# Two-layer decoder trunk on eight cores: measured durations in the ordering, the last tile's tail by halves, early matmuls on constants, two tiles' norms ahead of the second mixer

## The diff under test

Assumed durations, semaphore delays and the landing time of a DMA in the simulation get other values, and one PSUM bank's worth is kept for the next operation that takes banks. Fourteen matmuls on constants are recorded behind the first modulation vectors. Tiles 1 and 0 of mixer 1 are both normed in its `pre`, each from one load in pieces of 512 KB, with tile 1's result in weight slot 9; the weight slots of feed-forward 1 are renumbered for it. For the last tile, `tail` takes the place of `ff2(t, 1)` and `final_norm`: the first 256 tokens go through product, norm and store, and then the other 256.

```diff
-    SEM_LAT = 0.12
+    SLACK = 0.3
+    TAIL = {"pe": 0.0, "act": 0.09, "dve": 0.085, "pool": 0.0, "sp": 0.0}
+    SEEN = {("pe", "pe"): 0.0, ("pe", "act"): 0.15, ("pe", "dve"): 0.11, ("act", "act"): 0.17, ("dve", "dve"): 0.17,
+            ("act", "dve"): 0.1, ("dve", "act"): 0.1, ("act", "pe"): 0.145 + SLACK, ("dve", "pe"): 0.145 + SLACK}
+    SEM_LAT = 0.15
+    LANDS = {"pool": 5.0, "sp": 4.0}
...
-                if q == "pe" and len(ops[i].take) > nfree:
-                    continue
+                if q == "pe" and len(ops[i].take) > nfree - (len(ops[takers[-1]].take) if takers and takers[-1] != i else 0):
+                    if ops[i].take:
+                        continue
...
-                end = dma_free[q] + 2.0
+                end = dma_free[q] + self.LANDS[q]
             else:
                 end = start + o.cost
-                free[q] = end
+                free[q] = end - min(self.TAIL[q], 0.5 * o.cost)
...
-                P.op("pe", fT, [Kb[u], b_small], [bank[BT]], 0.4)
+                P.op("pe", fT, [Kb[u], b_small], [bank[BT]], 0.223)
...
-                P.op("pe", fU, [kdTb[u]] + vb, [bank[BU[0]], bank[BU[1]]], 0.8)
+                P.op("pe", fU, [kdTb[u]] + vb, [bank[BU[0]], bank[BU[1]]], 0.36)
...
+            bkw = next_main()
+            def fw(e):
+                ins = None
+                for k in range(14):
+                    ins = mm(e, ps[:, bkw, :], ones128[:], consts[:, C_CMASK:C_CMASK + 256].bitcast(BF16), True, True, True)
+                return ins
+            P.op("pe", fw, [b_consts, b_small, b_mod[0][1]], [bank[bkw]], 6.0)
...
+                def tail(t):
+                    xa = xas[t % 2]
+                    w = TT // 2
...
+                    for th in range(2):
+                        cut = slice(th * w, th * w + w)
...
+                        for c in range(8):
...
+                                for fl in range(16):
+                                    ins = mm(e, ps[:, bk, 0:w], w2[4 + fl // 4][:, fl % 4, c * 128:(c + 1) * 128],
+                                             hid[fl][:, cut], fl == 0, fl == 15)
...
+                            stt(xa[:, c, cut], ps[:, bk, 0:w], mod(l, 5, c), xa[:, c, cut], ALU.mult, ALU.add,
+                                [bank[bk], xh[c], b_mod[l][5]], [xh[c]], 0.42)
...
+                        act(fiv[:, cut], ps[:, bk, 0:w], AF.Ln, [bank[bk], b_small], [ih], 0.45, T_EXP, epsc[:, 0:1])
+                        act(fiv[:, cut], fiv[:, cut], AF.Exp, [ih], [ih], 0.4, T_EXP, scale=-0.5)
+                        for q in range(4):
+                            for c in (2 * q, 2 * q + 1):
+                                stt(xa[:, c, cut], xa[:, c, cut], vc(V_FING, c), fiv[:, cut], ALU.mult, ALU.mult,
+                                    [xh[c], ih, b_vcol], [xh[c]], 0.42)
+                            dma("sp", out_d[t, :, 2 * q:2 * q + 2, cut], xa[:, 2 * q:2 * q + 2, cut], xh[2 * q:2 * q + 2],
+                                [Buf("o")], ssem[th][q], 1 << 18)
...
-                h1, hb1 = R.take("m1h1", [128, 8, TT], BF16, 8)
+                h1, hb1 = Region(9 * SLOT).take("m1h1", [128, 8, TT], BF16, 8)
+                R = Region(168 * KB)
...
                 def pre():
                     P.key_shift = -300
-                    n1a(0)
-                    n1i(0)
-                    n1b(0)
+                    for t in (1, 0):
+                        h, hb = hs[t], hbs[t]
+                        for q in range(4):
+                            dma("sp", xr[:, 2 * q:2 * q + 2, :], xs_d[t, :, 2 * q:2 * q + 2, :],
+                                xsb[t][2 * q:2 * q + 2], xrb[2 * q:2 * q + 2], xls[q], 1 << 19)
+                        for c in range(8):
+                            act(h[:, c, :], xr[:, c, :], AF.Square, [xrb[c]], [hb[c]])
+                        bk = next_main()
+                        group8(bk, lambda k: onesD[:], lambda k: h[:, k, :], [b_small] + hb)
+                        norm_inv(bk, invB, b_inv)
+                        for c in range(8):
+                            tb = c % 2
+                            tt(tmp[:, tb, :], xr[:, c, :], invB, ALU.mult, [xrb[c], b_inv], [tmpb[tb]])
+                            act(h[:, c, :], tmp[:, tb, :], AF.Identity, [tmpb[tb], b_mod[1][0], b_s1[1][0]], [hb[c]], 0.8,
+                                bias=mod(1, 0, c), scale=scol(1, 0, c))
...
-                    n1a(1)
                     v_rs()
-                    n1i(1)
                     v_ln()
-                    n1b(1)
...
-            f1 = ffn(1, True, [2, 7, 8, 9, 6, 0, 12, 13], [10, 11, 4, 5, 15, 1, 3, 14])
+            f1 = ffn(1, True, [2, 7, 8, 10, 6, 0, 12, 13], [11, 4, 5, 9, 15, 1, 3, 14])
```

More of the change, by code:

```diff
@@ L137, in op @@
                 if x.w is not None:
-                    assert b.w is not None and x.w < b.w, (b.name, x.name)
+                    assert b.w is not None and x.w <= b.w, (b.name, x.name)
                     preds.add(x.w)
@@ L200, in schedule @@
         left = len(ops)
+        takers = sorted((o.i for o in ops if o.take), key=lambda i: -ops[i].key)
         while left:
@@ L216, in schedule @@
             if q == "pe":
+                while takers and ops[takers[-1]].end is not None:
+                    takers.pop()
                 nfree = sum(1 for b in range(self.NBANK) if not bheld[b] and bfree[b] <= t + 1e-9)
@@ L267, in schedule @@
                         po = ops[p]
-                        lat = 0.0 if (po.q == x.q and x.q == "pe") else self.SEM_LAT
+                        lat = 0.1 if po.dsem is not None else self.SEEN.get((po.q, x.q), self.SEM_LAT)
                         if po.end + lat > r:
@@ L429, in mm, with act @@
                 return e.matmul(out, lhsT, rhs, start=start, stop=stop, skip_group_check=skip)
-            def act(out, in_, func, reads, writes, cost=0.6, table=None, bias=None, scale=1.0):
+            def act(out, in_, func, reads, writes, cost=0.61, table=None, bias=None, scale=1.0):
                 if bias is None:
@@ L460, in next_main, with group8 @@
                 return P.bank()
-            def group8(bk, lhs, rhs, reads, n=8, start=True, stop=True, cost=1.73):
+            def group8(bk, lhs, rhs, reads, n=8, start=True, stop=True, cost=1.727):
                 pairs = [(lhs(k), rhs(k)) for k in range(n)]
@@ L546, in f @@
                     return ins
-                P.op("pe", f, [b, b_sil], [bank[bk]], 0.55)
+                P.op("pe", f, [b, b_sil], [bank[bk]], 0.379)
                 col = l * 48 + pc * 2
@@ L638, in norm_b @@
                     tt(tmp[:, tb, :], xr[:, s, :], invB, ALU.mult, [xrb[s], b_inv], [tmpb[tb]])
-                    act(h[:, c, :], tmp[:, tb, :], AF.Identity, [tmpb[tb], b_mod[l][sh], b_s1[l][which]], [hb[c]], 0.75,
+                    act(h[:, c, :], tmp[:, tb, :], AF.Identity, [tmpb[tb], b_mod[l][sh], b_s1[l][which]], [hb[c]], 0.8,
                         bias=mod(l, sh, c), scale=scol(l, which, c))
@@ L741, in fS @@
                     return ins
-                P.op("pe", fS, [Kb[u], Qb[2 * u]], [bank[BSC]], 0.8)
+                P.op("pe", fS, [Kb[u], Qb[2 * u]], [bank[BSC]], 0.233)
                 tt(scT[:, u, :].rearrange("p (g t) -> p g t", t=128), ps[:, BSC, :].rearrange("p (g t) -> p g t", t=128),
@@ L765, in fI @@
                     return ins
-                P.op("pe", fI, [scTb[u]] + vb, [bank[BO]], 0.4)
+                P.op("pe", fI, [scTb[u]] + vb, [bank[BO]], 0.223)
                 act(Sb[:, u * 8, :], Sc[:, j, :], AF.Copy, [Scb[j]], [Sbb[u * 8]], 0.28)
@@ L786, in fX @@
                         return ins
-                    P.op("pe", fX, [Qb[2 * u], Qb[2 * u + 1]] + Sbb[u * 8 + part * 4:u * 8 + part * 4 + 4], [bank[BO]], 0.4)
+                    P.op("pe", fX, [Qb[2 * u], Qb[2 * u + 1]] + Sbb[u * 8 + part * 4:u * 8 + part * 4 + 4], [bank[BO]], 0.117)
                 act(osq, ps[:, BO, :], AF.Square, [bank[BO]], [osqb])
                 BZ = next_main()
-                P.op("pe", lambda e: mm(e, ps[:, BZ, :], ones128[:], osq, True, True), [osqb, b_small], [bank[BZ]], 0.25)
+                P.op("pe", lambda e: mm(e, ps[:, BZ, :], ones128[:], osq, True, True), [osqb, b_small], [bank[BZ]], 0.216)
                 act(invo, ps[:, BZ, :], AF.Ln, [bank[BZ], b_small], [invob], 0.7, T_EXP, epsc[:, 0:1])
@@ L803, in m0_conv @@
                 bk = m0_proj(t, WH, j, [avb])
-                act(z[:, 0:2], hal[:, j, 0:2], AF.Copy, [halb[j]], [zb], 0.22)
+                act(z[:, 0:2], hal[:, j, 0:2], AF.Copy, [halb[j]], [zb], 0.19)
                 tt(z[:, 2:TT + 2], ps[:, bk, :], av, ALU.mult, [bank[bk], avb], [zb])
-                act(acc[:, r, :], z[:, 2:TT + 2], AF.Identity, [zb, b_vcol], [accb[r]], 0.75, bias=vc(V_CONVB, j),
+                act(acc[:, r, :], z[:, 2:TT + 2], AF.Identity, [zb, b_vcol], [accb[r]], 0.8, bias=vc(V_CONVB, j),
                     scale=vc(V_CONVW, 8 + j))
-                act(hal[:, j, 0:2], z[:, TT:TT + 2], AF.Copy, [zb], [halb[j]], 0.22)
```

(51 more changed lines are left out.)

## What the kernel has to compute

```python
for layer in range(2):
    sh1, sc1, g1, sh2, sc2, g2 = ada_modulation(c, ada_w[layer], ada_b[layer])   # silu(c) @ w + b
    h = rmsnorm(x, norm_mix_g[layer]) * (1.0 + sc1) + sh1
    if layer == 0:
        p = h @ w_in0                                   # seven parts of 512 columns
        y = concat(short_conv_mixer(...), hgrn2_mixer(...)) @ w_out0
    else:
        z = gelu(h @ w_in1 + b_in1)
        y = spatial_gating_mixer(z, ...) @ w_out1       # chunks of 128 positions
    x = x + g1 * y
    h = rmsnorm(x, norm_ffn_g[layer]) * (1.0 + sc2) + sh2
    x = x + g2 * (square(relu(h @ w_ff1[layer])) @ w_ff2[layer])
return rmsnorm(x, final_g)
```

## Where the time went without the edit

| what | value |
|---|---|
| time, median of 3 runs | 2879.95 us (2876.72 to 2883.79) |
| profiled execution, its own time | 2877.11 us |
| its span on the slowest core (core 5) | 2875.6 us |
| spans of the eight cores | 2845.4 to 2875.6 us |
| TensorE (PE) busy | 2748.3 us, 96% of the span |
| VectorE (DVE), ScalarE (ACT) busy | 1393.5 us, 1276.9 us |
| mean granted TensorE clock, core 5 | 0.984 |

### Profiler output for the unedited kernel

How to read it: one execution, slowest core, us unless ns; L and a number is a source line. 1 busy time by engine, 2 the same in 40 slices (tenths; PEclk the granted TensorE clock), 3 DMA queues, 4 the chain that set the end, 5 groups by cost and what they waited for, 6 DMA issues and landing times.

```text
span 2875.6 us, 40978 instructions; the slowest of 8 cores (2845.4 to 2875.6 us)
## 1 busy us (share of the span) xinstructions
PE 2748.3 (96%) x14271; PEld 1270.3 (44%) x14271; DVE 1393.5 (48%) x2567; ACT 1276.9 (44%) x2023; POOL 80.1 (3%) x99
## 2 busy tenths in 40 slices
PE   3989999989999999999998999998999999999998
PEld 1444444444444444444444444443444444444443
DVE  1778888784323323233232776763435335345343
ACT  3767777783313313223232776743324324224232
POOL 1000000000000000000000000000000000000000
PEclk7999999999999999999999999999999999999999
DMA  9864444389614034043058566669011011011000
GB/s 179 148 148 126 130 131 132 118 158 177 124 26 88 27 62 88 8 81 81 4 118 162 166 196 189 180 174 198 1 59 59 1 59 59 1 59 59 1 30 30
DMA packets 174603, 275.88 MB, mean 96 GB/s; under 512 B 11456, under 2 KB 84928, under 8 KB 174400
## 3 DMA queue, kind: packets, MB, share of 16 engines
q1 hardware_dynamic: 89936, 198.81, 22.0%
q0 software_dynamic: 84464, 74.45, 18.4%
HBM read 280.56 MB, written 67.11 MB: 121 GB/s over the span
## 4 chain that ended last, share of the span: by engine, by line
PE 84%; DMA 7%; DVE 3%; issue 3%; ACT 3%; SPq 0%; DVEq 0%; ACTq 0%; POOLq 0%
PE ps L429 84%; DMA sb_arena<-ada_w 3%; DMA sb_arena<-xs 3%; ACT sb_arena L433 2%; DVE sb_arena L442 1%; DVE sb_arena L439 1%; DMA xs<-sb_arena 1%; ACT sb_arena L435 1%; DMA sb_arena<-w_in 1%; ACT L339 0%; SPq L453 0%; PE ps L725 0%; DVE sb_arena L693 0%; DVE sb_arena L1121 0%; DVEq L337 0%
## 5 line engine op out<-in xcount | busy, mean ns | idle before, releaser
L429 PE MATMUL ps<-sb_arena 128*128 128x512 bf16 (+3 forms) x13185 | 2691.1, 366 | 42.5 <-ACT sb_arena L433 9.3
L429 PEld LDWEIGHTS ps<-sb_arena 128*128 128x128 bf16 (+1 forms) x13185 | 1222.2, 98 | 1478.7 <-issue 91.7
L439 DVE TENSOR_TENSOR sb_arena<-sb_arena 128x512 bf16<-128x512 bf16 (+3 forms) x1224 | 659.3, 550 | 799.5 <-ACT sb_arena L433 743.9
L433 ACT ACTIVATE sb_arena<-ps 128x512 bf16<-128x512 f32 (+2 forms) x705 | 413.3, 597 | 1122.4 <-PE ps L429 1076.6
L442 DVE SCALAR_TENSOR_TENSOR sb_arena<-ps,sb_modc,sb_arena 128x512 f32<-128x512 f32 x384 | 287.4, 749 | 507.3 <-PE ps L429 457.9
L433 ACT ACTIVATE sb_arena<-sb_arena 128x512 f32<-128x512 f32 (+4 forms) x720 | 383.2, 564 | 252.8 <-DVE sb_arena L442 87.5
L435 ACT ACTIVATE sb_arena<-sb_arena,sb_modc,sb_s1c 128x512 bf16<-128x512 f32 x256 | 201.6, 812 | 122.0 <-DVE sb_arena L439 101.3
L339 ACT ACT_TABLE_LOAD x116 | 148.8, 1283 | 2.0
L439 DVE TENSOR_TENSOR sb_arena<-ps,sb_arena 128x512 f32<-128x512 f32 (+1 forms) x128 | 87.3, 684 | 26.9 <-PE ps L429 26.0
L442 DVE SCALAR_TENSOR_TENSOR sb_arena<-sb_arena,sb_vcol 128x512 f32<-128x512 f32 x128 | 90.9, 747 | 14.1 <-ACT sb_arena L433 10.9
L442 DVE SCALAR_TENSOR_TENSOR sb_arena<-sb_arena,ps 128x128 f32<-128x128 f32 x256 | 87.3, 342 | 18.5 <-PE ps L429 11.5
(11 more groups left out here) (39 smaller groups left out, 222.0 us busy)
## 6 DMA issues: line engine op xcount, KB each, us to landing
sb_arena<-xs SPq DMA_DIRECT2D x192, 256.0 KB, 5.1
sb_arena<-x SPq DMA_DIRECT2D x160, 256.0 KB, 4.6
xs<-sb_arena SPq DMA_DIRECT2D x128, 256.0 KB, 5.1
sb_arena<-xs SPq DMA_DIRECT2D x64, 512.0 KB, 6.2
sb_arena<-w_ff POOLq DMA_DIRECT2D x32, 1024.0 KB, 20.4
sb_arena<-ada_w POOLq DMA_DIRECT2D x48, 512.0 KB, 8.2
xs<-sb_arena SPq DMA_DIRECT2D x32, 512.0 KB, 3.1
out<-sb_arena SPq DMA_DIRECT2D x32, 512.0 KB, 2.7
```

What stands on the lines that cost most here:

```text
L429: return e.matmul(out, lhsT, rhs, start=start, stop=stop, skip_group_check=skip)
L433: f = lambda e: e.activation(out=out, in_=in_, func=func, scale=scale)
L439: return P.op(q, lambda e: e.tensor_tensor(out=out, in0=in0, in1=in1, op=op), reads, writes, cost)
```

## Forecast, written ahead of the run

TensorE, busy 2748 of 2876 us, was the bound, so gains lay only where it idled, ran at the lower clock or had ended. Savings of 11, 2.6 and 3.7 us, ordering zero, sum to 17: 2863 us, between 2848 and 2877.

## Measured

The kernel now needs 0.92% less time.

The changed kernel takes 0.9908 of the time before (95% interval 0.9886 to 0.9931): 2852.45, 2854.29 and 2854.30 us against 2879.95 us. (A median of the first three runs, 3001.28 us, holds two executions in which one die ran at a lower clock; they are left out.) The profiled execution took 2852.45 us.

What follows compares the result with a forecast made beforehand.

Steps and rivals of the forecast that it cites:

- the step from feed-forward 0 to mixer 1: Between these stages: loading each norm's tile once and norming tile 1 early should win back 11 of about 15 us.
- the early matmuls: At the start: fourteen matmuls on constants fill about 6 us of a weight wait, so the clock is up, saving 2.6 us.
- the last tile: At the end: half the columns per operation cuts 14.7 us after the last wide matmul to 11, saving 3.7 us.
- the ordering: In the other stretches: the ordering has little idle time to find, put at zero, give or take 6 us.
- the three stretches that the prediction added up: Before mixer 1: TensorE idle 3.8, 3.5 and 2.8 us, lower clocks costing up to 3.4 and 1.8 more, about 15 us.
- The strongest way to a slower kernel: Slot 9's weight loads only behind mixer 1's last u product; some 25 us of stalls would end near 2888 us.

## Looking back

### Why the prediction was right, and where its sum was wrong

The prediction was faster, 2863 us, from a sum of 17 us: 11 at the step from feed-forward 0 to mixer 1, 2.6 from the early matmuls and 3.7 at the last tile. The kernel came to about 2854, some 26 us faster. The direction and the largest term were right. The term that failed is the ordering, which was put at zero; two small terms were too large. These errors partly cancel, so that the sum came as near as it did is in part luck.

**The main cause is the end of two sets of stops of TensorE.** Its matmul work, counted at full clock, is about the same (2723.4 and 2723.9 us in the mean of the cores; the second count holds the fourteen early matmuls, 14 x 0.216 = 3.0 us), while its idle time fell from 117.8 to 97.0 us and the loss to the half clock from 18.5 to 14.8. One half of the gain is the early norms of mixer 1, with their new way of loading: with them alone the kernel took 0.9959 of the time (0.9946 to 0.9973). The other half is the new ordering, that is, the new assumed durations, delays, landing times and bank reserve: with it alone the kernel took 0.9955 (0.9939 to 0.9972).

**The step from feed-forward 0 to mixer 1 (11 of 15 us expected): right.** From 1500 to 1620 us, which holds the three stretches that the prediction added up, the cores lost 11.0 us in the mean and now lose 0.9; with the norms alone the mean span fell by 12.5 us. The reason given was one load in place of two while the DMA engines are full. That the way of loading decides was shown: with both norms early, but each tile read twice through the ring of four buffers, the kernel took 0.9964 of the time (0.9941 to 0.9988), no better than with the new ordering alone. That the halved reading alone does it was not shown, since the ring went too. In the kernel before, ScalarE stops for 7.62 us after the first four squares of a norm, on the first read of the tile, and TensorE stops for 7.27 us behind it; with all eight pieces in place the squares run without a stop.

**The ordering (put at zero, give or take 6 us): wrong; alone it took 10.6 us off the mean span.** The step of the prediction that failed is the claim that the other stretches had little idle time to find. Feed-forward 0 held 8.7 us of lost time, in the main waits for modulation weights; with the new ordering alone 2.2 us are left, and in the whole change 1.8. Mixer 0 lost 4.0 us less with the new ordering alone, and the step to feed-forward 1 lost 2.6 us more. All stages together account for 7.5 of the 10.6 us; the rest stays open. The trace of the kernel before held the stops of feed-forward 0 already: from 660 to 1500 us TensorE of core 5 was busy for 831.76 of 840 us, and 7.7 us of the rest were four waits for these weights. One such stop, in the timeline of the kernel before (core 5) and of the kernel after (core 7):

```profile
793.44 0.54 PE L429 MATMUL ps<-sb_siluc,sb_arena 128*128 128x1 bf16 x16 [2.52 <-DMA sb_arena<-ada_w]
```

```profile
792.68 0.54 PE L440 MATMUL ps<-sb_siluc,sb_arena 128*128 128x1 bf16 x16 [1.22 <-DMA sb_arena<-ada_w]
```

The old ordering counted 0.9 us for the issue, 1 MB at 233 GB/s (4.5 us) and 2.0 us for the landing: 7.4 us. The chain of waits before (start, length) has this load in it:

```profile
782.41 10.78 DMA sb_arena<-ada_w
```

It took 10.78 us. The simulation thus put the matmul where the weight had not yet come, and TensorE, which takes its operations in the order found, stopped there. With 5.0 us it counts 10.4. With the landing times alone changed, feed-forward 0 lost 1.3 us instead of 8.7; with all else of the new ordering but the old landing times it lost 8.6. For a transfer by this path the Trainium skill (DMA: Bandwidth & Descriptors, "Anatomy of one DMA — SWDGE (gpsimd) path") gives about 2.0 us plus the bytes at 436 GB/s; an estimate from that page for 1 MB is 4.4 us. The trace does not agree in this busy kernel: the median from issue to landing of these loads was 8.2 us before (core 5) and 9.3 after (core 7), and the measurement decides. The loads themselves hardly changed: in feed-forward 0 the median over all cores was 8.3 us before and 7.9 after.

The ordering's gain is not a sum of its parts. With the landing times alone the kernel took 2878.87 us (a single run), and mixer 0 lost 7.4 us more; the other new numbers with the old landing times took 1.0017 of the time (0.9978 to 1.0056). Only together did mixer 0 lose less than before, by 4.0 us. Why the two need each other there was not found.

**The early matmuls (2.6 us): the mechanism stopped half way, and no gain of theirs was seen.** The prediction was that fourteen of them would leave the clock up for the first 24 wide matmuls. They end 3.1 us before the first weight in the slowest core. The records show the full clock from 50.1 us and half clock again from 53.5 to 56.9 us. The Trainium skill (TensorE: Matmul & The Clock Gate, "HAM oscillation — how this bites in real kernels") says that waits for a DMA between bursts of matmuls throw the clock back; the trace agrees, with a stop of 3.1 us. The first 24 wide matmuls took 7.22 us in the mean of the cores, against 7.38 with the new ordering and no early matmuls. With 30 early ones they took 5.39 us, and still 48.8 us passed from the start of the first to that of the 200th, against 48.7 with none: what the clock saved became waiting for the next weight and the norm. The changed kernel without its early matmuls was not run, so a small effect on when the first weight lands is not excluded.

**The last tile by halves (3.7 us): right in kind, worth 1.0 us.** This is read from the traces; the halves were not run by themselves. From the last square of hidden units to the end 41.5 us passed before and 40.5 after, in the mean of the cores. Behind the last product 3.0 us went in the slowest core (14.7 to 11.7). Two costs were missed. A group of the tail takes all sixteen hidden tiles as one operation, where it was two groups of eight, so the first matmul waits 1.42 us for the last hidden tile. And the 256 half-wide matmuls need 28.2 us, where 128 x 0.216 = 27.6 were needed, although the prediction had them cost no more in sum.

**The strongest way to a slower kernel did not happen.** It was that weight slot 9, which now holds a normed tile until the end of mixer 1, gets its weight late and adds some 25 us of stops at the step to feed-forward 1. That step did lose more, 16.9 us against 13.5. But with the early norms and the renumbered slots alone it lost 11.6, and with the landing times alone 17.3: the loss came with the landing times, and not with the slot.

### What to carry to other kernels

Where a simulation orders the work, read each of its assumed durations against the trace, DMA landings first: a landing time that is 3 us short can become a stop of the engine that needs the load, even in a stage that looks full (here four stops in 840 us on the slowest core). Change such numbers together and measure the whole, since parts that gain jointly can gain nothing apart. Where a step between stages is full of DMA, the way of loading (here one read into buffers that hold a whole tile) can decide whether early work fits; early work whose loads come late holds up, on a shared engine, the stage that it runs beside. And matmuls that keep the clock up save only what the next load does not take back.

### What the runs showed of the hardware that was not expected

With early matmuls the granted clock went with the stop behind them. With thirty early matmuls the stop before the first weight was 0.2 to 2.9 us, no half clock followed at once on any core, and the first 24 wide matmuls took 5.34 to 5.56 us. With fourteen early matmuls and both norms early but each tile read twice, core 5 had a stop of 1.6 us: no half clock followed at once either, and the first 24 took 5.34 us. In the other seven cores of that kernel and in all cores of the changed kernel the stop was 3.1 us or longer, and a stretch of half clock of 3.4 to 6.8 us followed.

The clock that was kept was not time that was kept. The core with the stop of 1.6 us fell to half clock from 65.3 to 68.7 us, and needed 52.1 us from the start of its first wide matmul to that of the 200th, where the other seven cores needed 47.7 to 49.1.
